# RWKV-7 chunk inverse: VectorE block transposes replaced by a second matmul recurrence

## The diff under test

The transposes are gone. R and T are both carried on by TensorE: a new group `l1` transposes the level 0 matrix against the identity, and VectorE forms T from it; in levels 1 to 4 a second correction group (`dR`, operands exchanged) updates R beside the one (`dT`) that updates T, and VectorE subtracts both. Level 5 stays as it was.

```diff
--- before.py
+++ after.py
@@ -630,7 +630,11 @@
                     modulation("values", l, c)
                     for d in range(2):
                         B = RW_D[d]
-                        eng.wait_ge(vec_rwkv.sem, vec_rwkv.at("drained", "gk", l, c, d))
+                        eng.wait_ge(vec_rwkv.sem, vec_rwkv.at("level", l, c, d, 0))
+                        ps = mid.fill("l1", l, c, d)
+                        for free in mid.freed():
+                            eng.wait_ge(*free)
+                        per_head(ps, 64, cell(B + BT), idq).then_inc(mid_filled.sem, mid_filled.step(("l1", l, c, d)))
                         eng.wait_ge(act_rwkv.sem, act_rwkv.at("drained", "vT", l, c))
                         ps = mid.fill("mv", l, c, d)
                         for free in mid.freed():
@@ -640,7 +644,10 @@
                         for d in range(2):
                             B = RW_D[d]
                             eng.wait_ge(pool_rwkv.sem, pool_rwkv.at("level", l, c, d, j))
-                            eng.wait_ge(vec_rwkv.sem, vec_rwkv.at("T", l, c, d, j - 1))
+                            if j == 1:
+                                eng.wait_ge(vec_rwkv.sem, vec_rwkv.at("drained", "l1", l, c, d))
+                            else:
+                                eng.wait_ge(vec_rwkv.sem, vec_rwkv.at("drained", "dT", l, c, d, j - 1))
                             ps = mid.fill("Z", l, c, d, j)
                             for free in mid.freed():
                                 eng.wait_ge(*free)
@@ -648,13 +655,13 @@
                         for d in range(2):
                             B = RW_D[d]
                             eng.wait_ge(act_rwkv.sem, act_rwkv.at("drained", "Z", l, c, d, j))
-                            eng.wait_ge(vec_rwkv.sem, vec_rwkv.at("T transposed", l, c, d, j - 1))
+                            if j > 1:
+                                eng.wait_ge(vec_rwkv.sem, vec_rwkv.at("drained", "dR", l, c, d, j - 1))
                             if j < 5:
                                 ps = mid.fill("dT", l, c, d, j)
                                 for free in mid.freed():
                                     eng.wait_ge(*free)
                                 per_head(ps, 64, cell(B + RR), cell(B + MT)).then_inc(mid_filled.sem, mid_filled.step(("dT", l, c, d, j)))
-                                continue
                             ps = mid.fill("dR", l, c, d, j)
                             for free in mid.freed():
                                 eng.wait_ge(*free)
@@ -1220,9 +1227,6 @@
                         eng.wait_ge(vec_rwkv.sem, vec_rwkv.n)
                         tt(chunks(B + RR), ident64(kc), chunks(B + BT), ALU.subtract).then_inc(vec_rwkv.sem, vec_rwkv.step(("R first", l, c, d)))
                         eng.wait_ge(vec_rwkv.sem, vec_rwkv.n)
-                        vec_rwkv.also(("T transposed", l, c, d, 0))
-                        nc.vector.transpose(wk(B + TT), wk(B + RR)).then_inc(vec_rwkv.sem, vec_rwkv.step(("T", l, c, d, 0)))
-                        eng.wait_ge(vec_rwkv.sem, vec_rwkv.n)
 
                     modulation("kk", l, c)
                     for d in range(2):
@@ -1247,16 +1251,20 @@
                             values()
                     first_level(1)
                     modulation("values", l, c)
+                    for d in range(2):
+                        B = RW_D[d]
+                        eng.wait_ge(mid_filled.sem, mid_filled.at("l1", l, c, d))
+                        tt(chunks(B + TT), ident64(kc), mid.get("l1", l, c, d).rearrange("p (m t) -> p m t", t=64),
+                                    ALU.subtract).then_inc(vec_rwkv.sem, vec_rwkv.step(("drained", "l1", l, c, d)))
+                        eng.wait_ge(vec_rwkv.sem, vec_rwkv.n)
                     for j in range(1, 6):
                         for d in range(2):
                             B = RW_D[d]
-                            n, o = ("dT", TT) if j < 5 else ("dR", RR)
-                            eng.wait_ge(mid_filled.sem, mid_filled.at(n, l, c, d, j))
-                            tt(wk(B + o), wk(B + o), mid.get(n, l, c, d, j), ALU.subtract).then_inc(vec_rwkv.sem, vec_rwkv.step(("drained", n, l, c, d, j)))
-                            eng.wait_ge(vec_rwkv.sem, vec_rwkv.n)
-                            if j < 5:
-                                vec_rwkv.also(("T", l, c, d, j))
-                                nc.vector.transpose(wk(B + RR), wk(B + TT)).then_inc(vec_rwkv.sem, vec_rwkv.step(("T transposed", l, c, d, j)))
+                            for n, o in (("dT", TT), ("dR", RR)):
+                                if n == "dT" and j == 5:
+                                    continue
+                                eng.wait_ge(mid_filled.sem, mid_filled.at(n, l, c, d, j))
+                                tt(wk(B + o), wk(B + o), mid.get(n, l, c, d, j), ALU.subtract).then_inc(vec_rwkv.sem, vec_rwkv.step(("drained", n, l, c, d, j)))
                                 eng.wait_ge(vec_rwkv.sem, vec_rwkv.n)
                         if j == 2:
                             stt(ks, ks, pcol(l, "rk", c), r[:, lo:N], ALU.mult, ALU.mult).then_inc(vec_rwkv.sem, vec_rwkv.step(("bonus terms", l, c)))
```

## The computation

```python
def step(S, inp):
    r_t, lw_t, k_t, v_t, kk_t, a_t = inp
    s_kk = jnp.einsum('bhvk,bhk->bhv', S, kk_t)
    S = (S * jnp.exp(lw_t)[:, :, None, :]
         - s_kk[..., None] * (a_t * kk_t)[:, :, None, :]
         + v_t[..., None] * k_t[:, :, None, :])
    return S, jnp.einsum('bhvk,bhk->bhv', S, r_t)
```

## The kernel as it stood

| | |
|---|---|
| time, median of 3 (range) | 2469.55 us (2465.7 to 2472.76) |
| profiled execution: time, span | 2465.7 us, 2463.9 us |
| PE / PEld busy | 2219.0 us (90%) / 1856.6 us (75%) |
| DVE / ACT / POOL busy | 1344.9 us (55%) / 983.4 us (40%) / 417.7 us (17%) |
| chain that ended last | PE 76%, DVE 13%, ACT 5%, issue 3% |
| granted TensorE clock, mean | 0.962 |

### One profiled run, no edit

One profiled execution on the slowest core, in us unless ns is written; L12 is line 12 of the kernel. 1 busy time (PEld: TensorE's weight loads), 2 busy tenths in 40 slices (PEclk: granted clock), 3 DMA queues, 4 the chain that ended last, 5 costly groups with the idle time before them and its releaser, 6 DMA issues.

```text
span 2463.9 us, 50673 instructions
## 1 busy us (share of the span) xinstructions
PE 2219.0 (90%) x21418; PEld 1856.6 (75%) x21418; DVE 1344.9 (55%) x1931; ACT 983.4 (40%) x1387; POOL 417.7 (17%) x395
## 2 busy tenths in 40 slices
PE   5988989889899899989999989788888888898998
PEld 2655768677778688867888867677876777898998
DVE  3346565646456643355444456466576555566666
ACT  3534332323355322334223336443343365445544
POOL 0001322314133400000000000042242345200000
PEclk8999999999999999999999999899999999999999
DMA  6532412223111132322222224210000022355553
GB/s 246 207 103 74 154 62 105 89 85 138 62 61 61 48 98 94 127 88 86 95 94 94 94 86 155 74 51 28 3 28 28 3 86 69 100 184 177 175 180 128
DMA packets 64448, 241.34 MB, mean 98 GB/s; under 512 B 7136, under 2 KB 8288, under 8 KB 62816
## 3 DMA queue, kind: packets, MB, share of 16 engines
q1 hardware_dynamic: 62064, 218.66, 26.5%
q10 hardware_dynamic: 2160, 19.46, 2.0%
HBM read 231.79 MB, written 6.29 MB: 97 GB/s over the span
## 4 chain that ended last, share of the span: by engine, by line
PE 76%; DVE 13%; ACT 5%; issue 3%; POOL 1%; DMA 1%; DVEq 0%; ACTq 0%; POOLq 0%; SPq 0%
PE psum L396 17%; PE psum L398 17%; PE psum L397 17%; PE psum L451 10%; PE psum L460 2%; PE psum L766 2%; PE psum L702 1%; DMA weight_ring<-in_weights 1%; PE psum L490 1%; PE psum L428 1%; PE psum L429 1%; PE psum L430 1%; DVE work L1255 1%; ACT weights_high L1462 1%; DVE weight_ring_parts L967 1%
## 5 line engine op out<-in xcount | busy, mean ns | idle before, releaser
L396 PE MATMUL psum<-normed_high,weights_high 128*128 128x512 f32 (+1 forms) x1592 | 580.7, 365 | 43.3 <-DVE weight_ring_parts L967 12.7
L967 DVE TENSOR_TENSOR weight_ring_parts<-weight_ring,weights_high 128x1024 fp32r<-128x1024 f32 (+1 forms) x327 | 415.2, 1270 | 282.9 <-ACT weights_high L1462 275.8
L397 PE MATMUL psum<-normed_low_part,weights_high 128*128 128x512 f32 (+1 forms) x1592 | 567.3, 356 | 0.0
L398 PE MATMUL psum<-normed_high,weight_ring_parts 128*128 128x512 f32 (+1 forms) x1592 | 566.9, 356 | 0.0
L1462 ACT ACTIVATE weights_high<-weight_ring 128x1024 fp32r<-128x1024 f32 (+1 forms) x327 | 340.0, 1040 | 195.8 <-PE psum L398 141.5
L396 PEld LDWEIGHTS psum<-normed_high,weights_high 128*128 128x128 f32 x1592 | 311.7, 196 | 109.7 <-issue 52.6
L398 PEld LDWEIGHTS psum<-normed_high,weight_ring_parts 128*128 128x128 f32 x1592 | 310.7, 195 | 41.4
L397 PEld LDWEIGHTS psum<-normed_low_part,weights_high 128*128 128x128 f32 x1592 | 312.1, 196 | 38.6 <-issue 0.8
L451 PE MATMUL psum<-work 64*64 64x64 f32 (+1 forms) x7040 | 244.0, 224 | 28.3 <-ACT work L1707 10.5
L451 PEld LDWEIGHTS psum<-work 64*64 64x64 f32 x7040 | 233.4, 135 | 37.4 <-issue 26.9
L396 PE MATMUL psum<-hidden_high,weights_high 128*128 128x512 f32 (+1 forms) x512 | 173.1, 338 | 3.7 <-DVE hidden_low L1409 3.7
(11 more groups left out here) (233 smaller groups left out, 3534.6 us busy)
## 6 DMA issues: line engine op xcount, KB each, us to landing
weight_ring<-in_weights SPq DMA_DIRECT2D x407, 512.0 KB, 3.5
x_scratch<-work ACTq DMA_DIRECT2D x2, 2048.0 KB, 8.6
weight_ring<-in_weights SPq DMA_DIRECT2D x16, 256.0 KB, 2.7
work<-x_scratch ACTq DMA_DIRECT2D x2, 2048.0 KB, 8.3
work<-in_ret_constants ACTq DMA_DIRECT2D x2, 1152.0 KB, 13.4
work<-in_x ACTq DMA_DIRECT2D x1, 2048.0 KB, 14.0
constants<-in_constants ACTq DMA_DIRECT2D x1, 1315.0 KB, 8.2
work<-in_small_weights ACTq DMA_DIRECT2D x1, 1152.0 KB, 5.1
```

The lines of the kernel that those rows point to most:

```text
L396: mm(ps, w[0][:, cols], x[0], start=first, stop=False)
L397: mm(ps, w[0][:, cols], x[1], start=False, stop=False)
L398: return mm(ps, w[1][:, cols], x[0], start=False, stop=last)
L967: tt(ring_r[:, i % RING, o], ring[:, i % RING, o], high[:, n % HIGHS, o].bitcast(F32), ALU.subtract).then_inc(vec_split.sem, vec_split.ste ...
```

## Forecast, written ahead of the run

The prediction took TensorE to bound the kernel where the change acts: 82 us of added groups, less 10 us taken back from waits, plus 10 us of "issue", made 82 us more, so 2551 us, range 2535 to 2563.

## Timing with the edit

Slower: a run takes 3.5% more time than it did.

The changed kernel takes 2555.97 us (median; 2546.59 to 2562.05) against 2468.33 us before (2465.7 to 2472.76): a ratio of 1.0347, 95% interval 1.0323 to 1.0369, so 3.5% slower. The profiled execution of the changed kernel has a span of 2554.5 us.

A forecast was written before the change was run, and what follows sets the result against it.

The forecast's parts named there:

- TensorE bounds the level stretch: In the level stretch the chain of waits is one unbroken run of TensorE pieces, idle between them hundredths of a microsecond.
- the rival which the prediction put aside: Levels: VectorE and ScalarE's round trip sets the period, extra groups fill TensorE's waits; about 2465 us; within 0.3% 0.02, faster 0.01.
- A group costs 1.03 us, 82 us in all: TensorE, first level and levels 1 to 4: 80 added groups of 32 records at 1.03 us each, 82 us.
- The removed transposes are worth nothing: VectorE: 80 transposes of 0.71 us give way to 80 subtractions of 0.69 us; even, and none on the chain.
- Each drain fits under the next group, so no new wait: Two PSUM banks used in turn: each drain of 0.6 to 0.7 us fits under the next group of 1.03 us.
- 10 us taken back from waits: TensorE's waits for L1255 (5.6 us), L1219 (6.9 us) and GpSimd (1.8 us): 10 us of them hide added work.
- 10 us more of "issue": TensorE stood 33.9 us in "issue" over 8,832 records; by that share 2,560 more records add about 10 us.

## Afterwards

### Why the prediction was right, and where two of its steps were not

**The main cause.** The change moved work from VectorE, which had slack, to TensorE, which had almost none: 80 more groups of 16 products of 64x64x64. In the RWKV-7 stretches (the branch's work in layers 0 and 1, cut at the same points in both kernels) the time rose by 79.2 us and TensorE's busy time by 81.6 us, while its idle time hardly changed (79.8 to 77.4 us). Issuing 80 groups of that kind a second time in the old kernel, with nothing else changed, made it 70 us slower by the medians (2539.5 against 2469.5 us) and 73 us by the profiled spans. The whole change made it 88 us slower (2556.0 against 2468.3 us), 91 us by the profiled spans.

**TensorE bounds the level stretch: right in layer 0, incomplete in layer 1.** The prediction read this from one stretch of layer 0, where the old chain was a run of TensorE's pieces; the new one is too, with six groups per level in 6.09 us instead of four in about 4.0 us. In layer 1 the old chain ran through VectorE: subtraction, transpose, subtraction, then 64 matmul records, 4.49 us for a level. That is close to the rival which the prediction put aside, that a round trip over other engines sets the level's period. It gave almost no room, because the four groups left TensorE idle for only about 0.3 us of a level (15 waits, 4.6 us in all of layer 1). With six groups, at 6.16 us per level, TensorE bounds layer 1 as well. Layer 0's stretch grew by 40.9 us and layer 1's by 38.3 us.

**A group costs 1.03 us, 82 us in all: right as busy time, a little high as time.** 81.6 us of busy time for 2,562 records is 1.02 us per 32 records; in elapsed time the stretches grew by 0.99 us per group. With only the 16 groups of the first level added, they grew by 1.24 us per group; by difference, a second correction group costs 0.93 us, and a group repeated back to back in the old kernel cost 0.88 us. So 1.03 us is an average over unlike cases.

**The removed transposes are worth nothing: right.** With the 64 transposes of the levels cut to 32 columns (0.21 us instead of 0.71 us each) the old kernel took 2472.6 us, 1.0013 of before, with 1 inside the interval. The Trainium skill, "VectorE: DVE Perf Modes", section "Rules for kernel authors", calls the VectorE transpose the fastest for blocks of 32x32 within a bank. The traces agree per operation: 0.71 us on VectorE stands against a group of about 1 us on TensorE plus a subtraction of 0.69 us. What decided the time, though, was which engine had room.

**Each drain fits under the next group, so no new wait: right in the levels, wrong at the first level.** With the added groups cut from 16 products to 2, the changed kernel still took 2532.4 us, and TensorE's matmuls stood 46.1 us waiting for their bank; at full length that wait was absent. The turn is tight. In the first level of layer 1 the group that transposes the second direction's matrix did wait for its bank, 0.30 us each time, 1.2 us in all. The Trainium skill, "PSUM — Partial Sum Buffer", section "PSUM bank collisions raise a hardware error", says to guard PSUM by bank and quadrant, or more simply by bank. This kernel guards by bank, so a group waits until the whole of the one before it in that bank is drained; the waits of 0.82 us on a drain of 0.69 us show what that costs when the group in between is short.

**10 us taken back from waits: the step that failed first.** The prediction took this from TensorE's waits for the levels' subtraction (5.6 us), for the level 0 matrix (6.9 us) and for GpSimd (1.8 us). The last two figures include the idle time of the weight loads, which run beside the matmuls; the matmuls themselves waited 5.6, 3.2 and 0.2 us. These 9.0 us did go, but other waits grew: 3.3 us more for VectorE's preparation of a column tile in layer 1 (3.0 us more with the repeated groups too), 2.8 us more of "issue", 1.2 us for the new bank turn. Idle time in the stretches fell by 2.4 us only. With the first level's part alone, which was to fit partly into a wait in layer 1, busy time rose by 16.6 us and idle time by 3.3 us. Waits listed before a group are room only if the next dependence does not move with them.

**10 us more of "issue": the step that failed second.** The prediction scaled 33.9 us of "issue" by the number of records. Of the 33.9 us only 7.0 us were idle time of matmuls; 26.9 us belonged to the weight loads. The matmuls' part went to 9.8 us with 2,560 more records, and to 10.5 us in the old kernel with shortened transposes and no more records, so the number of records does not explain it.

**What filled the gap.** The two wrong terms cancel, which is luck: the forecast of 2551 us came from 82 us, and 79 us were found in the stretches. The profiled span had 11 us more outside them: 3.6 us ahead of the first, and 9 us behind the second, where the same work ran at a granted clock of 0.93 to 0.94 against 0.96 to 0.97, less 1 us between the two. This part was in no step of the prediction. It is not shown to be caused by the change. The profile of the run with the first level's part alone had it as well (windows of 278.2 and 244.7 us against 273.4 and 241.1 us before), and that of the run with repeated groups, with as many matmuls as the changed kernel, did not (273.7 and 241.1 us), though its first stretch began 3.1 us later than before as well. The mean clock of the whole program also differs between executions of one kernel: the two of the changed kernel at a mean clock of 0.962 took 2544.6 and 2546.6 us, the three at 0.955 to 0.956 took 2556.3 to 2562.1 us. Why some executions get the lower clock stays open.

### What to carry to other kernels

Before work is moved between engines, look at the chain in that very stretch: replacing a cheap operation on an engine with slack by one on the engine that has none costs the full length of what is added, and here what was removed brought nothing. Look in every stretch where the change acts: layer 0 and layer 1 of this kernel had different chains in the same code. Price the addition by a run of the same groups in the trace, and do not credit it with idle time listed for a line unless the wait behind it stays where it is, and unless it is idle time of the matmuls and not of the weight loads beside them. When two PSUM banks are used in turn, compare the length of each group with the drain of the bank it will need next; shortening a group below that turns products into waits.

### What the runs showed of the hardware that was not expected

- "issue" time of the matmuls before the small groups is not proportional to their number: 7.0 us before, 9.8 us with 2,560 more records, and 10.5 us with the old number of records and shortened transposes.
- A group of 32 records issued directly behind its twin cost 0.88 us of elapsed time (69.6 us for 2,529 records), against 0.99 us for the average added group of the change (79.2 us for 2,562 records).
- The granted clock of identical work late in the program differed between profiled executions, 0.96 to 0.97 against 0.93 to 0.94, and was worth 9 us in 515 us. That is a tenth of the effect under study here, so stretches should be compared, not only totals.
